# Sample V rows in pieces, stores and sums reordered in the convolution-gate stage

**Profile.** The page is one execution under the profiler, slowest core; times in us unless marked ns, Lnnn a source line. Parts: engine busy times, 40 slices in busy tenths (PEclk is TensorE's granted clock), DMA queues, the critical chain, the costliest instruction groups (busy, mean ns, idle before and its releaser), DMA issues.

```text
span 1068.9 us, 21864 instructions
## 1 busy us (share of the span) xinstructions
PE 1011.3 (95%) x8334; PEld 981.4 (92%) x8334; DVE 603.5 (56%) x904; ACT 434.5 (41%) x712; POOL 130.9 (12%) x190
## 2 busy tenths in 40 slices
PE   2899999999989999999599999999999999999998
PEld 2899999899889889988588989999999999999998
DVE  3677788689678788876534454554432224443221
ACT  4424335635634544563631433344531115443221
POOL 4000010340330240045000022200000000000000
PEclk8999999999999999999799999999999999999999
DMA  6232686777788569358325222444444443443542
GB/s 181 80 97 80 207 275 207 194 258 237 190 235 296 164 170 346 117 137 248 118 84 201 77 76 80 126 130 132 134 148 129 137 148 121 145 144 122 168 138 69
DMA packets 173332, 169.58 MB, mean 159 GB/s; under 512 B 8171, under 2 KB 163083, under 8 KB 170552
## 3 DMA queue, kind: packets, MB, share of 16 engines
q1 hardware_dynamic: 163271, 138.49, 41.1%
q0 software_dynamic: 9984, 30.09, 10.1%
HBM read 159.19 MB, written 64.86 MB: 210 GB/s over the span
## 4 chain that ended last, share of the span: by engine, by line
PE 84%; DMA 4%; ACT 3%; DVE 3%; issue 2%; POOL 1%; SPq 1%; DVEq 0%; ACTq 0%; POOLq 0%
PE ps L690 76%; DMA w_raw<-in_w_in_dram 3%; PE ps L630 1%; PE ps L617 1%; ACT w_high L1011 1%; DMA chan_rows<-in_norm_g_dram 1%; PE ps L579 1%; PE ps L586 1%; POOL gate_a L1693 1%; PE ps L806 1%; PE ps L604 1%; PE ps L608 0%; PE ps L795 0%; DVE w_low L1286 0%; DVE conv L1417 0%
## 5 line engine op out<-in xcount | busy, mean ns | idle before, releaser
L1286 DVE TENSOR_TENSOR w_low<-w_raw,w_high 128x1024 fp32r<-128x1024 f32 x152 | 189.6, 1248 | 333.4 <-ACT w_high L1011 333.2
L1011 ACT ACTIVATE w_high<-w_raw 128x1024 fp32r<-128x1024 f32 x152 | 161.0, 1059 | 495.2 <-PE ps L690 442.6
L690 PE MATMUL ps<-x_high,w_high 128*128 128x260 f32 x1600 | 330.6, 288 | 15.1 <-DVE w_low L1286 7.6
L690 PE MATMUL ps<-x_high,w_low 128*128 128x260 f32 x1600 | 324.5, 285 | 0.0
L690 PE MATMUL ps<-x_low,w_high 128*128 128x260 f32 x1600 | 324.1, 284 | 0.0
L690 PEld LDWEIGHTS ps<-x_high,w_high 128*128 128x128 f32 x1600 | 249.1, 190 | 21.0 <-issue 8.7
L690 PEld LDWEIGHTS ps<-x_high,w_low 128*128 128x128 f32 x1600 | 249.0, 190 | 0.0
L690 PEld LDWEIGHTS ps<-x_low,w_high 128*128 128x128 f32 x1600 | 249.0, 190 | 0.0
L1194 DVE SCALAR_TENSOR_TENSOR conv<-u_in,chan,conv x240 | 167.9, 746 | 9.4 <-DVE conv L1194 7.9
L690 PE MATMUL ps<-hid_high,w_high 128*128 128x260 f32 x512 | 103.7, 284 | 0.0
L690 PE MATMUL ps<-hid_high,w_low 128*128 128x260 f32 x512 | 103.1, 283 | 0.0
(11 more groups left out here) (245 smaller groups left out, 1039.4 us busy)
## 6 DMA issues: line engine op xcount, KB each, us to landing
w_raw<-in_w_in_dram SPq DMA_DIRECT2D x68, 512.0 KB, 4.4
w_raw<-in_w_ff_dram SPq DMA_DIRECT2D x64, 512.0 KB, 4.0
out_dram<-in_cache_v_dram SPq DMA_DIRECT2D x64, 256.0 KB, 8.1
out_dram<-in_cache_k_dram SPq DMA_DIRECT2D x64, 256.0 KB, 4.0
out_dram<-in_cache_k_dram SPq DMA_DIRECT2D x8, 1022.0 KB, 9.0
out_dram<-in_cache_v_dram SPq DMA_DIRECT2D x8, 1022.0 KB, 10.0
k<-in_cache_k_dram POOLq DMA_DIRECT2D x8, 512.0 KB, 8.8
q<-new_qkv POOLq DMA_DIRECT2D x8, 512.0 KB, 7.7
```

The source lines that it names most:

```text
L690: mm = pe.matmul(out[:, h, :], w[:, k, n0:n0 + P], x[:, k0 + k, h * HT:(h + 1) * HT], start=(first and k == 0 and n == 0), stop=(last and ...
L1011: act.activation(w_high[a % 2][:, :, :], w_raw[a % 2][:, :, :], ACT.Copy).then_inc(cast_done, 1)
L1286: dve.tensor_tensor(w_low[a % 2][:, :, :], w_raw[a % 2][:, :, :], w_high[a % 2][:, :, :].bitcast(F32), ALU.subtract).then_inc(split_done, 1)
```

**Old kernel.**

| what | before |
|---|---|
| median of 3 runs | 1072.15 us (1072.02 to 1073.77) |
| profiled execution, span from first to last instruction | 1068.9 us |
| TensorE matmul busy | 1011.3 us (95%) |
| VectorE, ScalarE, GpSimd busy | 603.5 us (56%), 434.5 us (41%), 130.9 us (12%) |
| mean granted TensorE clock | 0.982 |
| weight loads from w_in, 512 KB each, x68 | median 4.4 us from issue to landing |
| V cache loads, 2048 KB, 2048 KB and 1024 KB | 11.6, 20.5 and 19.9 us to landing |
| state rows to the output, 928 KB | 13.0 us to landing |
| DMA | mean 159 GB/s |

**Task.**

```python
xn = rmsnorm(x, norm1_g)
q, k, v, glu, gates = split(xn @ w_in)
# prompt: banded dilated attention; sample: one query per batch row against the cache
kc = concat([k_buf, k_new], axis=1); vc = concat([v_buf, v_new], axis=1)
s = einsum('bthe,btmhe->bhtm', q, kc[:, idx]) * ATTN_SCALE
o = einsum('bhtm,btmhe->bthe', exp(s - lse), vc[:, idx])   # sample P.V
a = combine_groups(o, lse) @ w_attn_out
c = silu(layernorm(causal_dwconv(u_ext, conv_w, conv_b))) @ w_conv_out
m = sigmoid(g_a) * a + sigmoid(g_c) * c
h = x + m @ w_o
y = h + square(relu(rmsnorm(h, norm2_g) @ w_ff1)) @ w_ff2
# outputs: y, the new prompt caches, the shifted sample caches, the convolution states
```

**Patch.** The last of four GpSimd additions to the channel sums moves ahead of the gate and statistics stores of its round. The V caches of three groups, loaded before by one transfer each, are loaded by batch row: three transfers per row, rows 2 to 7 each behind a freed gate tile. The convolution states stay among them; the state rows and the six stores of new cache rows move behind the merge and the sum of squares. On TensorE the transposes of the probabilities, sample P.V and the selection matmuls each move behind one more unit, and the consumers of these on VectorE and ScalarE with them.

```diff
--- before.py
+++ after.py
@@ -744,6 +744,7 @@
             for j in range(8):
                 unit(U_CGATE + j, 0, 0, tile(j, 0, 0), x_high, x_low).then_inc(unit_done, 1)
                 if j == 0:
+                    pe.wait_ge(gate_copied, 2 + 8)
                     pe.wait_ge(c_summed, 1 + KT)
                     for h in range(2):
                         for odd in range(2):
@@ -770,7 +771,7 @@
                         mm = pe.transpose(ps[0:64, 4, at:at + n], s_score[0:n, g, :], ident[0:n, 0:n])
                         at += n
                     mm.then_inc(s_tr, 1)
-                if j == 5:
+                if j == 6:
                     pe.wait_ge(s_pn, 1)
                     at = 0
                     for g in range(G):
@@ -783,11 +784,11 @@
             for j in range(8):
                 unit(U_COUT + j, 0, 0, tile(8 + j, 0, 0), c_high, c_low,
                      ready=(lambda k: pe.wait_ge(c_low_done, k + 1)) if j == 0 else None).then_inc(unit_done, 1)
-                if j == 0:
+                if j == 1:
                     pe.wait_ge(s_ptc, 2)
-                    pe.wait_ge(v_in[0], 16)
-                    pe.wait_ge(v_in[1], 16)
-                    pe.wait_ge(v_in[2], 32)
+                    pe.wait_ge(v_in[0], 16 * TS)
+                    pe.wait_ge(v_in[1], 16 * TS)
+                    pe.wait_ge(v_in[2], 16 * TS + 16)
                     for half in range(2):
                         for g in range(G):
                             n = SROWS[g]
@@ -805,7 +806,7 @@
                     for y in range(2):
                         mm = pe.matmul(ps[:, 6 + y, :], head_sel[:, j - 1, :], row_w[:, y, :, :].rearrange("p b c -> p (b c)"), start=True, stop=True)
                     mm.then_inc(w_spread, 1)
-                if j == 2:
+                if j == 3:
                     pe.wait_ge(s_blk, 2)
                     for ct in range(4):
                         for half in range(2):
@@ -1104,7 +1105,7 @@
                 cast(U_COUT + j + 2, 0, 0)
                 act.wait_ge(tile_free, j + 1 + 2)
                 act.activation(gate_c[:, j, :], gate_c[:, j, :], ACT.Sigmoid).then_inc(gate_full, 1)
-                if j == 3:
+                if j == 4:
                     act.wait_ge(s_sel, 1)
                     act.activation(attn[:, :, TP:T], ps[:, 4, 0:4 * TS].rearrange("p (t b) -> p t b", t=4), ACT.Copy).then_inc(s_out, 1)
                     act.wait_ge(s_out, 1)
@@ -1468,7 +1469,7 @@
                     dve.tensor_tensor(away, away, ps[:, 7, :], ALU.mult).then_inc(row_step, 1)
                     dve.wait_ge(row_step, 7 + 2 * j)
                     dve.tensor_tensor(near, near, away, ALU.add).then_inc(mixed, 1)
-                if j == 1:
+                if j == 2:
                     dve.wait_ge(s_pv, 1)
                     pick = bass.AP(head_pick, 0, [[HEADS, P], [1, HEADS], [0, E]])
                     for half in range(2):
@@ -1621,6 +1622,15 @@
                 pool.dma_start(q2[64:67, :, :], qrow.rearrange("b g c -> g b c")[:, :, col]).then_inc(q2_in, 16)
                 pool.dma_start(k2[64:67, :, :], krow.rearrange("b g c -> g b c")[:, :, col]).then_inc(k2_in, 16)
 
+            def sum_channels(t):
+
+                pool.wait_ge(tap_done, 8 * GLU_TAPS + 2 * (CW - GLU_TAPS) * (t + 1))
+                pool.wait_ge(c_summed, 2 * t + 1)
+                pool.tensor_tensor(pool_mark[:, 1:2], eps_col[:, :], eps_col[:, :], ALU.mult).then_inc(pool_c, 1)
+                for odd in range(2):
+                    pool.tensor_tensor(c_sum[:, odd, :], c_sum[:, odd, :], conv[:, bass.ds(t * 2 + odd, 1), :].rearrange("p o c -> p (o c)"),
+                                       ALU.add).then_inc(c_summed, 1)
+
             load_keys(0)
 
 
@@ -1635,6 +1645,8 @@
                     pool.dma_start(scratch[n][:, :, col], new_tok[:, n, :, :]).then_inc(new_stored, 16)
                 pool.wait_ge(new_stored, 48 * t + 48)
                 load_queries(t)
+                if t == 3:
+                    sum_channels(t)
                 pool.wait_ge(gate_copied, 2 * t + 4)
                 pool.dma_start(gate_rows[:, bass.ds(t * 2, 2), :], gate_stage[:, :, :]).then_inc(gates_stored, 16)
 
@@ -1646,12 +1658,8 @@
                         pool.dma_start(stat_store[bass.ds(t * 8 + hh * 4, 4), 2 * kind + 1, :].rearrange("b (r j) -> r b j", r=RES),
                                        stat_rows[r0:r0 + RES, :].rearrange("r (b j) -> r b j", b=NB)).then_inc(stat_stored, 16)
 
-                pool.wait_ge(tap_done, 8 * GLU_TAPS + 2 * (CW - GLU_TAPS) * (t + 1))
-                pool.wait_ge(c_summed, 2 * t + 1)
-                pool.tensor_tensor(pool_mark[:, 1:2], eps_col[:, :], eps_col[:, :], ALU.mult).then_inc(pool_c, 1)
-                for odd in range(2):
-                    pool.tensor_tensor(c_sum[:, odd, :], c_sum[:, odd, :], conv[:, bass.ds(t * 2 + odd, 1), :].rearrange("p o c -> p (o c)"),
-                                       ALU.add).then_inc(c_summed, 1)
+                if t < 3:
+                    sum_channels(t)
                 pool.wait_ge(gates_stored, 16 * t + 16)
                 pool.wait_ge(kv_stored, 96 * t + 96)
                 pool.wait_ge(new_stored, 48 * t + 48)
@@ -1666,20 +1674,20 @@
             pool.dma_start(row_in, stat_store).then_inc(rows_in, 16)
 
             pool.wait_ge(tb_free, 2 + 4 * TB_PER_T)
-            pool.dma_start(kbuf[:, :, :], cache_tile(cache_v, 0)).then_inc(v_in[0], 16)
-            pool.dma_start(qbuf[:, :, :], cache_tile(cache_v, 1)).then_inc(v_in[1], 16)
             pool.wait_ge(s_red, 2 * NB)
-            pool.dma_start(kbuf2[0:64, :, :], cache_tile(cache_v, 2)).then_inc(v_in[2], 16)
-            pool.dma_start(kbuf2[64:67, :, :], vrow.rearrange("b g c -> g b c")).then_inc(v_in[2], 16)
-
-            pool.wait_ge(ut_copied, 1)
-            pool.dma_start(p_conv[0, 0], state_out[0:CW - 1, :]).then_inc(conv_out, 16)
-            pool.dma_start(s_conv[0][:, CW - 2, :], state_out[CW - 1:CW - 1 + TS, :]).then_inc(conv_out, 16)
-            pool.dma_start(s_conv[0][:, 0:CW - 2, :], state_conv[0][:, 1:CW - 1, :]).then_inc(new_rows, 16)
-            for g in range(G):
-                at_row = CACHE[g] - 1 if g < 2 else CACHE[g]
-                pool.dma_start(rows(sk[g])[:, at_row, :], krow[:, g, :]).then_inc(new_rows, 16)
-                pool.dma_start(rows(sv[g])[:, at_row, :], vrow[:, g, :]).then_inc(new_rows, 16)
+            for b in range(TS):
+
+                if b:
+                    pool.wait_ge(tile_free, b + 2)
+                pool.dma_start(kbuf[:, b, :], cache_tile(cache_v, 0)[:, b, :]).then_inc(v_in[0], 16)
+                pool.dma_start(qbuf[:, b, :], cache_tile(cache_v, 1)[:, b, :]).then_inc(v_in[1], 16)
+                pool.dma_start(kbuf2[0:64, b, :], cache_tile(cache_v, 2)[:, b, :]).then_inc(v_in[2], 16)
+                if b == 0:
+                    pool.dma_start(kbuf2[64:67, :, :], vrow.rearrange("b g c -> g b c")).then_inc(v_in[2], 16)
+                if b == 2:
+                    pool.wait_ge(ut_copied, 1)
+                    pool.dma_start(p_conv[0, 0], state_out[0:CW - 1, :]).then_inc(conv_out, 16)
+                    pool.dma_start(s_conv[0][:, CW - 2, :], state_out[CW - 1:CW - 1 + TS, :]).then_inc(conv_out, 16)
 
             pool.wait_ge(s_pv, 1)
             pool.dma_start(x_tok2[:, 0:NB, :], x_prompt[0].rearrange("(b p) d -> p b d", p=P)).then_inc(x2_in, 16)
@@ -1699,6 +1707,12 @@
                 else:
                     pool.wait_ge(hss_sum, k + 2)
                     pool.tensor_tensor(h_ss[:, :], h_ss[:, :], h_sq[:, k % 2, :], ALU.add).then_inc(hss_sum, 1)
+
+            pool.dma_start(s_conv[0][:, 0:CW - 2, :], state_conv[0][:, 1:CW - 1, :]).then_inc(new_rows, 16)
+            for g in range(G):
+                at_row = CACHE[g] - 1 if g < 2 else CACHE[g]
+                pool.dma_start(rows(sk[g])[:, at_row, :], krow[:, g, :]).then_inc(new_rows, 16)
+                pool.dma_start(rows(sv[g])[:, at_row, :], vrow[:, g, :]).then_inc(new_rows, 16)
 
             yp = y_prompt[0].rearrange("(b p) d -> p b d", p=P)
             ys = y_sample.rearrange("b s d -> (b s) d")
```

**Effect.** The edit saved 1.7% of the run time.

The kernel took 1053.28 us after the change (median of 4, 1051.08 to 1054.7) against 1072.21 us before: ratio 0.9826, 95% interval 0.9809 to 0.9843. It is faster by 1.7%, clear of the noise. The profiled execution took 1053.37 us; its span is 1051.6 us, and TensorE's granted clock over it 0.99 instead of 0.982.

What follows compares the result with a forecast made beforehand. The prediction took TensorE to bound the kernel in the convolution-gate stage; waits of 7.6, 2.6 and 4.0 us plus clock losses of 2.9 and about 2.5 sum to 19.6, less about 1.5, giving 1054 us, range 1048 to 1063.

Steps and rivals of the forecast that it cites:

- The late weight: Convolution-gate stage: TensorE waits 7.6 us for a split weight whose load took 21.89 us against a median of 4.4; this wait goes.
- The load lands inside its slack: Convolution-gate stage: with 1 MB of stores gone and V rows handed out per freed gate tile, the 7.6 us wait goes.
- The probabilities get a unit of cover: Convolution-gate stage: one more unit ahead of the sample probabilities' use removes TensorE's 4.0 us wait for them.
- the late cast: ScalarE works in order, so its cast of the late weight also delayed the LayerNorm and VectorE's chain to the probabilities.
- The sums come before the stores: Convolution-gate stage: GpSimd's last sums come before the gate store, which removes TensorE's 2.6 us wait for them.
- The clock loss: Behind the stall: granted clock 0.73; 2.9 us in three units and about 2.5 us in the unit before them return.
- the three waits: TensorE's waits in the convolution-gate stage, 14.2 us in all: sums 2.6, split weight 7.6, sample probabilities 4.0.
- a new small wait on VectorE's chain: About 1.5 us kept back from the gain, because TensorE now follows VectorE's chain more closely.
- The stores that moved behind the merge meet a half-idle DMA: Behind the merge: the state and new-row stores taken out of the stage meet a half-idle DMA; no cost was given.
- The strongest objection: Paced rows meet every remaining weight load; six overrunning slack by 3.5 us return 21 us, about 1075 us; slower 0.04.
- The sum: Total gain forecast for the convolution-gate stage, waits and clock loss together: 19.6 us, before about 1.5 us kept back.
- the reserve: The about 1.5 us kept back from the 19.6 us for a new small wait on VectorE's chain.

**Why the prediction was right.**

The main cause of the 18.9 us (1072.2 to 1053.3) is the way in which the V caches are loaded. Before, 5 MB of V rows went out in three large transfers and a small one, and a weight load among them took 21.9 us where 4.4 is the median; ScalarE waited 16.2 us for it, TensorE 7.6 us. ScalarE's wait in the trace of the kernel before:

```profile
ACT w_high L1011 <- DMA w_raw<-in_w_in_dram: 16.2, 1, 16.2
```

The stage is measured here from its first matmul to the end of ten units and P.V: 87.6 us before, 67.4 us after. Loading V row by row in the kernel before, with the sums and the order of TensorE's work left as they were and the stores still in the stage, cut it by 11.9 of the 20.2 us that the whole change cut; that kernel took 1063.8 us against 1072.5. Loading V in bulk in the changed kernel brought the late load (19.6 us) and a TensorE stall of 5.4 us back, the stage grew by 7.5 us, and the time rose from 1053.3 to 1063.8 us, part of which lies outside the stage.

Point by point:

- *The late weight is the largest wait, and the V rows cause it.* Right. The prediction blamed the state rows and the new-row stores (1 MB) as well, all issued at once. The trace has the V transfers issued from 486.8 to 490.0 us and the stores from 496.9 to 500.5, behind the late load (495.6). With the stores put back beside paced V rows the stage was as short as without them (67.4 us) and the kernel took 1054.2 us, so they were not needed for the gain. Beside V in bulk the load took 21.9 us with them and 19.6 without; the two kernels differ in more than the stores, so a share of theirs in the old stall is neither shown nor excluded.
- *The load lands inside its slack because the rows are handed out one per freed gate tile.* Half right. With the same small pieces and no pacing, the stage was only 2.3 us longer, and the kernel took 1054.1 us, not separable from 1053.3. Most of it (5.2 of 7.5 us) comes from cutting the transfers. Cutting also spreads their issue over 15.6 us instead of 3.1, so whether the load passes more easily because the transfers are small or because fewer bytes are queued ahead of it is not shown: in either form the V rows come from one GpSimd queue, and the DMA engines are full (busy shares of 1.04 and 1.06 from 498 to 514 us). The Trainium skill ("DMA: Bandwidth & Descriptors", section "Queues, rings and completion order") says that a DMA engine takes turns between queues a whole packet at a time; no run here shows these turns.
- *The probabilities get a unit of cover, worth 4.0 us of wait.* Right. With the earlier order alone put back TensorE waited 3.6 us and ran 2.5 us slower behind it; the kernel took 1059.6 us. That the late cast delayed the probabilities holds too (ready 55.6 us into the stage before, 45.1 us with only the V rows cut and paced), but TensorE was as late itself, and its wait for them fell only from 4.0 to 3.6 us.
- *The sums come before the stores, worth 2.6 us.* Right in kind. With the sums alone put back TensorE waited 2.7 us; in that profile a lower clock behind the wait cost another 3.1 us, and the kernel took 1058.2 us.
- *The clock loss goes with the stalls, about 5.4 us.* Right. The granted clock is 1.00 from 495 to 525 us in the kernel after, and three units take 17.30 to 17.48 us where the three behind the last wait took 20.17. The stage shrank by 20.2 us, and the three waits are 14.2 of them; that leaves 6.0 for the clock and small differences.
- *About 1.5 us kept back for a new small wait on VectorE's chain.* Not needed: TensorE's only wait from 475 to 560 us is the 0.8 us for ScalarE's copy ahead of the first unit, which was there before.
- *The stores that moved behind the merge meet a half-idle DMA.* Right: the DMA engines were 0.50 and 0.47 busy in the two stretches of 20 us around them (660 to 700 us), the state rows landed in 3.1 us, and from the end of P.V and the second output unit to the MLP both kernels take 132.5 us.
- *The strongest objection, that the paced rows meet every later weight load,* did not come true: weight loads in the stage took 5.3 us (median) with the V rows spread over all of it, and TensorE waited for none of them.

The sum was 19.6 us, less 1.5 kept back. The stage gave 20.2 us, and the timed runs 18.9; that the forecast of 1054 us came within 1 us of 1053.3 is luck in part, since the reserve was not needed and the timed gain fell 1.3 us short of the stage's. The single undoings cost 7.5, 6.4 and 5.8 us of the stage (V, order, sums), 19.7 in all, but they should not be added up: V alone brought 11.9 us when made first and cost 7.5 when undone last. Of these 4.4 us, 2.2 are the weight wait itself (7.6 us before, 5.4 with V put back in bulk), 0.4 the wait for the probabilities (4.0 to 3.6, covered in the changed kernel) and 1.3 the clock behind that wait (three units in 20.17 us before, 18.84 with V alone changed); small differences make up the rest. And the 3.1 us of clock in the run with the sums put back were not lost in the kernel before.

**What to carry to other kernels.**

When an engine that is 95% busy waits for a double-buffered load, look at what the other queues had in flight while that load was out. Here it paid to cut large loads that were not due until later into pieces, and a little more (2.3 us of the stage, too little to show in the timed runs) to hand these out by the progress of the work. Move what comes late behind one more unit of work: a wait of 3.6 us for the probabilities cost 2.5 us more in clock, though one of 2.5 us elsewhere cost next to none. Moving a transfer away is only worth something if it is the one in the way: one run with it put back tells.

**What the runs showed that was not expected.**

- Cutting the transfers mattered without any pacing. The load issued 16.1 us into the stage took 19.6 us beside V in bulk, 12.1 us beside unpaced pieces and 6.6 us beside paced ones, though in the first two the DMA engines moved about the same, 254 and 264 GB/s on the mean of the 28 to 29 us around. When that load went out, all of V (5 MB) had been issued in bulk, but only nine of the 24 pieces (1.9 MB) in the unpaced run. Fewer bytes in the queue may be the reason as well as smaller transfers; a run with small pieces issued as early as the bulk ones is missing.
- A wait of 2.5 to 2.7 us for the channel sums, at the same place in three profiles, cost no clock in two (granted 1.00 over the eight matmuls behind it, 2.02 us each time, where they take 1.75 without a wait) and 3.1 us in one (granted 0.50; 3.80 us, then a unit of 6.84). Why the same wait ends so differently is open.
- TensorE's clock stayed down for a while after such a wait: with the earlier order put back, the granted clock was 0.66 over the ten microseconds in which the wait of 3.6 us ended, though TensorE had work from then on. The Trainium skill ("TensorE: Matmul & The Clock Gate", "What's actually happening") knows two levels, 1.2 and 2.4 GHz, set by how busy the engine was. The trace agrees on the levels: the granted clock is 0.50 from 522.3 to 527.5 us, right behind the wait, and 1.00 from 530 us on, and the 0.66 is a mean of time at both.
